# Attention weighing with the values as the moving operand in plain fp32, and the division by the row sums made before the result is turned back

## The edit

The result of the weighing has queries on partitions in place of head dimensions: the turned probabilities (128 keys x 128 queries) are the stationary operand, the values (128 keys x 64) the moving one, in plain fp32, in both groups. Group A keeps no remainders of probabilities or values, so of each item's two banks ScalarE evicts the first and VectorE the second. VectorE multiplies four items' result (128 x 256) by the reciprocal row sums, one per query; TensorE turns it by four transposes of 128 x 64 into bank 7; VectorE copies 64 x 512 from there to H. The four transposes that spread the reciprocals over a row, ScalarE's copy of the second half in group A, the addition of the two halves and the multiplication by the spread row go.

```diff
@@ TensorE
-            def norm_row(p, b):
-                pe.wait_ge(ri_ok, p * 6 + b + 1)
+            def out_turn(p, b):
+                pe.wait_ge(o_sum, p * 6 + b + 1)
                 pe.wait_ge(o_done, p * 6 + b + O_FREE)
                 for t in range(4):
-                    mm = nc.tensor.transpose(ps[:, RBANK, cols(t, P)], rinv[:, b % 2, t:t + 1].to_broadcast([P, P]),
-                                             ident[:, :])
+                    mm = nc.tensor.transpose(ps[0:DH, RBANK, cols(t, P)], ot[:, t, :], ident[:, :])
                 mm.then_inc(r_rdy, 1)
...
-                if kind == "B":
-                    for kb, kn, n in todo:
-                        mm = nc.tensor.matmul(ps[0:DH, PVBANK, at:at + queries], VF[s][0:kn, k0 // P + kb, 0:DH],
-                                              PF[0:kn, (m // 2) % 2, n, c0:c0 + queries],
-                                              start=kb == 0, stop=kb == todo[-1][0])
-                    return mm
                 for kb, kn, n in todo:
-                    for x in (PTH, PTL):
-                        mm = nc.tensor.matmul(ps[:, PVBANK, at:at + queries], VT[s][0:kn, k0 // P + kb, :],
-                                              x[0:kn, (m // 2) % 2, n, c0:c0 + queries],
-                                              start=(kb == 0 and x is PTH), stop=(kb == todo[-1][0] and x is PTL))
+                    mm = nc.tensor.matmul(ps[:, PVBANK, cols(m % 4, DH)], PF[0:kn, (m // 2) % 2, n, c0:c0 + P],
+                                          VF[s][0:kn, k0 // P + kb, :], start=kb == 0, stop=kb == todo[-1][0])
...
-                if kind == "A" and m % 2 == 1:
-                    mm = weigh(kind, p, (m - 3) // 4, m - 3, 2 * P)
-                    if m % 4 == 1:
-                        mm.then_inc(pv_done, 1)
-                if kind == "B" and m % 2 == 0:
-                    weigh(kind, p, (m - 2) // 4, m - 2, P)
-                    mm = weigh(kind, p, (m - 2) // 4, m - 1, P)
+                if m % 2 == 0:
+                    weigh(kind, p, (m - 2) // 4, m - 2)
+                    mm = weigh(kind, p, (m - 2) // 4, m - 1)
@@ ScalarE
-                turned(kind, p, m, 0)
-                if kind == "A":
-                    turned(kind, p, m, 1)
-                else:
-                    act.wait_ge(t_rdy[1], fills(kind, p, ("T", m)))
+                turned(kind, p, m)
+                act.wait_ge(t_rdy[1], fills(kind, p, ("T", m)))
...
-                if over and own == "A":
-                    out_copy(*over)
@@ VectorE
-                dve.wait_ge(t_hi[b], fills(kind, p, ("T", m)))
-                nc.vector.tensor_tensor(turned_dst(PTL, m, w, b), turned_src(b, len(split_blocks(w)[b])),
-                                        turned_dst(PTH, m, w, b).bitcast(F32), ALU.subtract).then_inc(t_free[b], 1)
+                dve.wait_ge(t_rdy[1], fills(kind, p, ("T", m)))
+                nc.vector.tensor_copy(turned_dst(PF, m, w, 1), turned_src(1, len(split_blocks(w)[1]))).then_inc(t_free[1], 1)
...
             def out(kind, p, b):
+                dve.wait_ge(pv_done, p * 6 + b + 1)
+                dve.wait_ge(ri_ok, p * 6 + b + 1)
+                at_least(dve, r_rdy, p * 6 + b)
+                v = ps[:, PVBANK, 0:4 * DH].rearrange("p (a c) -> p a c", c=DH)
+                nc.vector.tensor_tensor(ot[:], v, rinv[:, b % 2, :].unsqueeze(2).to_broadcast([P, 4, DH]),
+                                        ALU.mult).then_inc(o_sum, 1)
+            def out_rows(p, b):
...
                 dve.wait_ge(r_rdy, p * 6 + b + 1)
-                dst = H[rows, bass.ds(p, 1), cols(g)].rearrange("p a n -> p (a n)")
-                nc.vector.tensor_tensor(dst, osum[rows, :], ps[rows, RBANK, :], ALU.mult).then_inc(o_done, 1)
+                dst = H[cols(s, DH), bass.ds(p, 1), cols(g)].rearrange("p a n -> p (a n)")
+                nc.vector.tensor_copy(dst, ps[0:DH, RBANK, :]).then_inc(o_done, 1)
```

More of the change, by code:

```diff
@@ L205, in build @@
         osum = c("osum", [GT])
+        ot = c("ot", [4, DH])
         TE = [c(f"TE{s}", [14, GRID]) for s in range(2)]
@@ L822, in value_src, with block_at @@
             return ps[:, TBANK + b, 0:6 * DH].rearrange("p (a c) -> p a c", c=DH)
[L824 to L831, removed]
+        def block_at(kind, p, m, before, lag):
+            if m % 4 != lag % 4:
+                return None
+            if m >= lag:
+                return kind, p, (m - lag) // 4
+            return (before, p - 1, 5) if before else None
         LAP = 4
@@ L956, in turn, with weigh @@
                     mm.then_inc(t_rdy[b], 1)
-            def norm_row(p, b):
-                pe.wait_ge(ri_ok, p * 6 + b + 1)
+            def out_turn(p, b):
+                pe.wait_ge(o_sum, p * 6 + b + 1)
                 pe.wait_ge(o_done, p * 6 + b + O_FREE)
+                pe.sem_inc(pe_passed, 1)
                 for t in range(4):
-                    mm = nc.tensor.transpose(ps[:, RBANK, cols(t, P)], rinv[:, b % 2, t:t + 1].to_broadcast([P, P]),
-                                             ident[:, :])
+                    mm = nc.tensor.transpose(ps[0:DH, RBANK, cols(t, P)], ot[:, t, :], ident[:, :])
                 mm.then_inc(r_rdy, 1)
-            def weigh(kind, p, b, m, queries):
+            def weigh(kind, p, b, m):
                 s = b // 3
                 k0, w, _, _ = window(kind, m)
-                at = (m % 4) * P
-                pe.wait_ge(t_free[0], fills(kind, p, ("T", m + queries // P - 1)) + T_FREE)
-                pe.wait_ge(t_free[1], fills(kind, p, ("T", m + queries // P - 1)) + T_FREE)
+                pe.wait_ge(t_free[0], fills(kind, p, ("T", m)) + T_FREE)
+                pe.wait_ge(t_free[1], fills(kind, p, ("T", m)) + T_FREE)
                 at_least(pe, o_sum, p * 6 + b)
@@ L1010, in step @@
                     turn(kind, p, m)
-                if m >= 3 or kind == "B" and m == 2:
+                if m >= 2:
                     weigh_step(kind, p, m)
@@ L1014, in step @@
                     weigh_step(before, p - 1, m + ITEMS)
-                if i is not None and m % 4 == 3:
-                    norm_row(p, m // 4)
+                over = block_at(kind, p, m, before, 6)
+                if over:
+                    out_turn(*over[1:])
                 if m == V1_AT and kind == "B":
@@ L1026, in s2_tensor @@
             every_pair(pe, step)
+            out_turn(NPAIR - 1, 5)
         def s2_scalar(act):
             def values(kind, p, s):
[L1030 to L1036, removed]
+                act.wait_ge(t_rdy[0], fills(kind, p, ("V", s)))
+                nc.scalar.activation(VF[s][:, 0:6, 0:DH], value_src(0), ACT.Copy).then_inc(t_free[0], 1)
             def exps(kind, p, m):
@@ L1043, in exps, with turned @@
                                      accum_out=rsum[:, m:m + 1]).then_inc(e_done, 1)
-            def turned(kind, p, m, b):
+            def turned(kind, p, m):
                 _, w, _, _ = window(kind, m)
[L1049 to L1052, removed]
-                else:
[L1054 to L1061, removed]
+                act.wait_ge(t_rdy[0], fills(kind, p, ("T", m)))
+                src = turned_src(0, len(split_blocks(w)[0]))
+                nc.scalar.activation(turned_dst(PF, m, w, 0), src, ACT.Copy).then_inc(t_free[0], 1)
             def step(kind, p, i, m, before, after):
-                own = kind if m > 1 else before
-                over = read_out(kind, p, m, before, False)
                 if i is None:
                     return
-                turned(kind, p, m, 0)
-                if kind == "A":
-                    turned(kind, p, m, 1)
-                else:
-                    act.wait_ge(t_rdy[1], fills(kind, p, ("T", m)))
+                turned(kind, p, m)
+                act.wait_ge(t_rdy[1], fills(kind, p, ("T", m)))
                 if m + 2 < ITEMS:
@@ L1121, in values_low @@
             def values_low(kind, p, s):
[L1122 to L1129, removed]
+                dve.wait_ge(t_rdy[1], fills(kind, p, ("V", s)))
+                nc.vector.tensor_copy(VF[s][:, 6:12, 0:DH], value_src(1)).then_inc(t_free[1], 1)
             def row_max(kind, p, m):
@@ L1147, in row_max, with turned_low @@
                                                    accum_out=nmax[:, m:m + 1]).then_inc(m_done, 1)
-            def turned_low(kind, p, m, b):
+            def turned_low(kind, p, m):
                 _, w, _, _ = window(kind, m)
[L1152 to L1156, removed]
-                dve.wait_ge(t_hi[b], fills(kind, p, ("T", m)))
-                nc.vector.tensor_tensor(turned_dst(PTL, m, w, b), turned_src(b, len(split_blocks(w)[b])),
-                                        turned_dst(PTH, m, w, b).bitcast(F32), ALU.subtract).then_inc(t_free[b], 1)
+                dve.wait_ge(t_rdy[1], fills(kind, p, ("T", m)))
+                nc.vector.tensor_copy(turned_dst(PF, m, w, 1), turned_src(1, len(split_blocks(w)[1]))).then_inc(t_free[1], 1)
             def inverse(p, b):
```

(31 more changed lines are left out.)

## The program it belongs to

```python
# group A: grouped-query attention, 8 query heads, 2 key/value heads
sc = einsum('bqkgd,bskd->bkgqs', qblk, k) * scale
p  = softmax(sc, axis=-1)
o  = einsum('bkgqs,bskd->bqkgd', p, v)            # all 512 or 1024 keys

# group B: neighbourhood attention, one query grid row of 64 against 8 rows of keys
sc = einsum('bqhd,bikhd->bhqik', q_row, k_strip) * scale + bias
p  = softmax(where(col_ok, sc, -inf))
o  = einsum('bhqik,bikhd->bqhd', p, v_strip)
```

## The kernel as it stood

| | |
|---|---|
| time, median of 3 runs | 2370.15 us (2367.65 to 2370.65) |
| the profiled execution: its own time, its span | 2365.32 us, 2363.2 us |
| TensorE matmuls, share of the span | 2241.5 us, 95% |
| TensorE weight loads | 1830.9 us, 77% |
| VectorE | 1625.1 us, 69% |
| ScalarE | 800.8 us, 34% |
| group A, first score to first score of group B (L944) | 355.8 to 630.6 us |
| group B, first to last score (L944) | 630.7 to 871.7 us |

### Profiler output for the unedited kernel

How to read it: one execution, slowest core, us unless ns; L and a number is a source line. 1 busy time by engine, 2 the same in 40 slices (tenths; PEclk the granted TensorE clock), 3 DMA queues, 4 the chain that set the end, 5 groups by cost and what they waited for, 6 DMA issues and landing times.

```text
span 2363.2 us, 30378 instructions
## 1 busy us (share of the span) xinstructions
PE 2241.5 (95%) x11036; PEld 1830.9 (77%) x11036; DVE 1625.1 (69%) x2130; ACT 800.8 (34%) x1281; POOL 296.7 (13%) x184
## 2 busy tenths in 40 slices
PE   6999998999899998998999999999999999987996
PEld 4777886777787777877888888888888888866884
DVE  7687527888866655674777767777677776776545
ACT  5222106777654543132222221222212222135223
POOL 6101001000000011430000000000000000015101
PEclk9999999999999998999999999999999999999997
DMA  5213346110255503000101101001011010110102
GB/s 166 103 71 129 134 142 146 27 27 14 49 110 108 105 5 134 36 27 27 36 27 36 36 27 36 32 30 36 27 36 36 27 36 27 36 53 19 45 27 107
DMA packets 51020, 137.47 MB, mean 58 GB/s; under 512 B 20240, under 2 KB 20752, under 8 KB 50960
## 3 DMA queue, kind: packets, MB, share of 16 engines
q1 hardware_dynamic: 50096, 135.55, 19.1%
q10 hardware_dynamic: 864, 1.13, 0.1%
HBM read 105.99 MB, written 30.67 MB: 58 GB/s over the span
## 4 chain that ended last, share of the span: by engine, by line
PE 69%; issue 23%; DVE 4%; POOL 2%; ACT 1%; DMA 1%; SPq 0%; POOLq 0%; ACTq 0%; DVEq 0%
PE ps L297 23%; PE ps L298 22%; PE ps L299 22%; POOL acc_a L915 1%; DVE WL L293 1%; POOL acc_b L915 1%; DVE NL L629 1%; PE ps L485 1%; PE ps L480 1%; DVE NL L1735 1%; DVE NL L1416 1%; DMA raw<-in_w 0%; DVE H L1907 0%; PE ps L1246 0%; DMA ident<-in_ident 0%
## 5 line engine op out<-in xcount | busy, mean ns | idle before, releaser
L297 PE MATMUL ps<-NH,WH 128*128 128x512 f32 x1896 | 755.1, 398 | 43.8 <-DVE WL L293 30.6
L298 PE MATMUL ps<-NL,WH 128*128 128x512 f32 x1896 | 742.2, 391 | 0.0
L299 PE MATMUL ps<-NH,WL 128*128 128x512 f32 x1896 | 742.1, 391 | 0.0
L297 PEld LDWEIGHTS ps<-NH,WH 128*128 128x128 f32 x1896 | 358.9, 189 | 129.0 <-issue 36.1
L298 PEld LDWEIGHTS ps<-NL,WH 128*128 128x128 f32 x1896 | 358.7, 189 | 79.6 <-issue 6.0
L299 PEld LDWEIGHTS ps<-NH,WL 128*128 128x128 f32 x1896 | 358.2, 189 | 75.3
L1667 DVE TENSOR_TENSOR H<-H,ps 128x512 f32<-128x512 f32 x480 | 305.5, 684 | 104.6 <-PE ps L299 104.6
L274 POOL TENSOR_TENSOR raw<-raw,gains 128x1024 f32<-128x1024 f32 x78 | 156.3, 2008 | 1376.0 <-DMA raw<-in_w 1365.7
L289 ACT ACTIVATE WH<-raw 128x1024 fp32r<-128x1024 f32 x104 | 109.9, 1057 | 571.5 <-PE ps L299 545.5
L297 PE MATMUL ps<-MH,WH 128*128 128x512 f32 x504 | 198.3, 394 | 5.8 <-DVE H L1742 5.7
L298 PE MATMUL ps<-ML,WH 128*128 128x512 f32 x504 | 197.0, 391 | 0.0
(11 more groups left out here) (166 smaller groups left out, 2781.7 us busy)
## 6 DMA issues: line engine op xcount, KB each, us to landing
raw<-in_w SPq DMA_DIRECT2D x102, 512.0 KB, 3.2
xst<-in_xT SPq DMA_DIRECT2D x24, 256.0 KB, 3.5
H<-in_xT SPq DMA_DIRECT2D x8, 768.0 KB, 9.9
out_yT<-H SPq DMA_DIRECT2D x24, 256.0 KB, 2.1
qkh<-oqh SPq DMA_DIRECT2D x5, 768.0 KB, 3.3
qkl<-oql SPq DMA_DIRECT2D x5, 768.0 KB, 4.9
qkh<-obh SPq DMA_DIRECT2D x5, 768.0 KB, 3.5
qkl<-obl SPq DMA_DIRECT2D x5, 768.0 KB, 5.9
```

What stands on the lines that cost most here:

```text
L297: nc.tensor.matmul(out, wh, xh, start=first, stop=False)
L298: nc.tensor.matmul(out, wh, xl, start=False, stop=False)
L299: return nc.tensor.matmul(out, wl, xh, start=False, stop=last)
```

## On the chip

The edit cost 1.4% of the run time.

| | before | after |
|---|---|---|
| time, median | 2369.56 us (2367.65 to 2370.65, 4 runs) | 2402.2 us (2399.68 to 2405.11, 4 runs) |
| ratio, 95% interval | | 1.0141 [1.0128, 1.0153] |
| profiled execution: time, span | 2365.32, 2363.2 us | 2402.34, 2400.6 us |
| group A (first score to first score of B) | 274.9 us | 302.2 us |
| group B (first to last score) | 241.0 us | 242.4 us |

The kernel is 1.4% slower. Of the 37.4 us between the two profiled spans, 27.3 lie in group A.

The account below looks back on a forecast made before the run. TensorE was taken to bound both attention groups. Terms 61 - 27 - 3 - 6 gave +25 us, about +40 at a slower pace; +30 was taken, so 2400 us, 8 in 10 between 2376 and 2422.

Parts of the forecast that it names:

- Two instructions per block, at the pace of the load: Group A's weighing on TensorE: two instructions at 0.107 us, 0.21 us a block against 0.12; 640 blocks cost about 61 us more.
- the new way out: Turning the result back: four transposes replace four, costing TensorE nothing.
- the turns' wait for the remainder's eviction: Group A: turns wait 29.8 us for this eviction; about 27 us expected back once each bank is freed in one step.
- shorter ends of items: Group A: shorter ends of items give back perhaps 3 us.
- the weighing's term: Group B: a weighing instruction goes from 0.118 us to 0.107 or a little more; some 830 instructions save 4 us or so.
- the scaling's place: Group B: the later place of the scaling on VectorE may save 2 us more.
- The end of the stage: End of the attention stage: the turning back adds about half a microsecond of latency.
- The strongest way to the other side: Weighing at about 0.08 us a start: A costs 26 us, gets 30 back, B saves 30; about 2335 us; faster given 0.08.
- The sum: Whole kernel: 61 - 27 - 3 - 6 = +25 us, about +40 at a pace of 0.118; +30 taken.

## Looking back

### Why the prediction was right

**The main cause.** The time rose by 32.6 us (2369.56 to 2402.2 us) because group A's weighing costs TensorE two instructions for each block of 128 queries and 128 keys in place of one, and each of the two is paced by loading a 128x128 stationary tile. Before, one fp32r matmul of 256 moving columns served two such blocks for the high part and another for the remainder, so a block cost one start of 0.120 us; after, it costs two of 0.109 us on average. On 640 blocks that is 1280 x 0.109 - 640 x 0.120 = 63 us, of which 60 fall in group A's stretch and 3 in group B's, where A's last items are weighed. Group A gave 32 us of it back and grew from 274.9 to 302.2 us.

**Two instructions per block, at the pace of the load.** The prediction read from group B's 16 instructions for 8 blocks that a plain fp32 matmul is two, and that held. For the pace it read 0.10 us from eight fp32 matmuls with a 128x128 stationary tile and one moving column, took 0.107, which no row gives, and wrote +61 us, where 640 x (0.214 - 0.12) is 60. The 0.10 was read too low: only the first of these starts is short (0.03 us), the others are 0.111 us apart, and after the change the starts inside a run are 0.112 us apart. A short first start, of 0.05 us, brings the mean of 32 down to 0.109, so that 0.107 came out near although the reading behind it was off. By 0.10 the term would have been 51 us.

That the load sets the pace is shown from both sides. With half the stationary columns, at the same count and with half of the results left out, an instruction fell to 0.063 us on average (0.058 inside a run) and the kernel to 2326.8 us. With 128 in place of 64 moving columns it stayed at 0.109 us and the kernel at 2402.84 us. The Trainium skill (TensorE: Matmul & The Clock Gate, LDWEIGHTS (loading the stationary operand)) says that the load takes its number of columns divided by 1.2, in ns, however deep the contraction. By that rule, an estimate from the page, 128 columns are 107 ns and 64 are 53; the trace agrees to 5 ns, with 112 and 58 ns inside a run. With half the stationary columns the moving side of 64 columns may be as long as the load, and no run here tells which of the two sets those 58 ns.

**The operands' new roles and the new way out** cost TensorE nothing, as forecast for the way out: its stretches, with the turns of the values, took 27.4 us before and 27.7 after. The kernel with the remainders gone and the old roles and old way out took 2405.99 us, 1.0150 of before [1.0133, 1.0167], 3.8 us more than the full change; roles and way out were not changed one by one. There the moving side has 128 fp32 columns, and the starts inside a run are 0.109 us apart. The Trainium skill (FP8 and Floating Point Precision, TensorE Precision Notes) says that true fp32 makes four passes through the array. Four passes of 128 columns, one column a cycle at 2.4 GHz, are an estimate from the page of 0.213 us; the granted clock in that stretch was 1.00, and the trace agrees, with two instructions to a block and 0.219 us for both.

**What group A gets back.** The prediction took 27 us from the turns' wait for the remainder's eviction and 3 us for shorter ends of items, 30 in all, and the stage got back 60 - 27 = 32 us (before rounding). The split was off both ways. With both evictions put back the turns waited 29.9 us again and group A grew by 22.9 us, so a wait of 29.8 us was worth 23 and not 27. The rest is 9 us and not 3. Of these, 6 us lie at the turns (79.9 us before, 74.1 with both evictions put back) and 3 at the weighings, which took 76.4 us before where 608 starts of 0.120 us make 73.0. In the kernel before, the weight loads of the turns and the weighings had 16.4 us of waits that the trace puts on their own issue, and 2.5 us for the addition of the two halves of the result. That the 9 us come from there is read from the traces and was not isolated.

**Group B: the size of the weighing's term held, its reason did not, and the scaling's was not seen.** The stage was to become 6 us faster: 4 because a matmul that took 0.118 us would take 0.107 or a little more on some 830 instructions (all of that step would have been 9), and 2 because the scaling would stand in a better place. It took 242.4 us for 241.0. Group B's own weighing did fall, from 99.9 to 96.2 us. But no faster pace did it: the 0.118 us was the mean of a run of 16 whose starts, but for the ends, were 0.109 us apart already, and after the change they are 0.112. The gain stands at the ends of the runs, and is whole (1.89 to 1.70 us for 16) only where scores follow; it is 1.84 us where the turning back follows, and with the blocks that are 64 keys deep 20 instructions went only from 2.76 to 2.69 us. Against these 3.7 us stand 3.1 us for the last items of group A, whose dearer weighing falls in this stretch (7.1 us for 4.0) and which the prediction did not place there, and 2 us at everything else. That is the size of what the granted clock cost in this execution: 0.97 between 780 and 840 us, where it had been 1.00, some 1.8 us. So the 2 us for the scaling's place are not to be seen. The turns' loads wait for evictions for 19.0 us in place of 12.3, and no run isolates that.

**The end of the stage** was to cost half a microsecond. From the last score to the last sum of squares it took 13.8 us in place of 10.3, but that is a matter of this one execution. The last handover in the kernel after (timeline at 906 to 916 us) is this:

```profile
907.60 3.51 PE L978 MATMUL ps<-VF,PF 128*128 128x64 f32 x16
...
911.14 0.42 DVE L1127 TENSOR_TENSOR ot<-ps,rinv 128x256 f32<-128x256 f32 x1 [2.17 <-PE ps L978]
911.68 0.61 PEld L965 LDWEIGHTS ps<-ident,ot 128*64 128x64 f32 x4 [0.77 <-issue]
911.72 1.03 PE L965 MATMUL ps<-ident,ot 128*64 128x128 f32 x4 [0.61 <-DVE ot L1127]
912.78 0.69 DVE L1135 COPY H<-ps 64x512 f32<-64x512 f32 x1 [1.22 <-PE ps L965]
```

The weighing of the last 16 took 3.51 us: the granted clock, 1.00 in the same stretch before, was 0.63 from 901 to 916 us and 0.50 from 906 us on. The kernel with both evictions put back in group A has the same code here and kept a clock of 1.00:

```profile
935.09 1.90 PE L978 MATMUL ps<-VF,PF 128*128 128x64 f32 x16
...
937.02 0.42 DVE L1138 TENSOR_TENSOR ot<-ps,rinv 128x256 f32<-128x256 f32 x1 [0.60 <-PE ps L978]
...
938.23 0.68 DVE L1146 COPY H<-ps 64x512 f32<-64x512 f32 x1 [0.78 <-PE ps L965]
```

Scale, turn and copy take 1.9 us there, where copy and product took 1.4 us before (879.86 to 881.27), and the whole end 10.7 us for 10.3. With twice the moving columns, again at a clock of 1.00, it took 11.0 us. So the half microsecond held, and some 3 us are the clock's. Why it fell before the end of the stage in this execution, and not in those two, is open.

**The strongest way to the other side** was that the matmuls with their short moving side go at 0.08 us a start (the prediction also calls their loads narrow, but each of them is a full 128 columns). They did not; only with half the stationary columns did they go faster than 0.08, and that kernel is 1.8% faster than the one before, with half of the results left out.

**The sum** was +25 us by its terms, +40 with a slower pace, and +30 was taken; the time rose by 32.6. That it came so near owes something to luck. In the profiled executions group A grew by 27.3 us where +31 was forecast, group B by 1.4 where -6 was, and the end of the stage by 3.5 where 0.5 was named and left out of the sum: together 32.2 us, but some 5 of them are the lower clock of that execution. The two profiled spans differ by 5.2 us more, behind the attention stage and in code that did not change (1481.2 us before, 1486.4 after). In the four experiments that part took 1484.9 to 1487.6 us, and the profiled execution before was itself 4.2 us faster than the median of its kernel, so those 5 us are most likely its own and no work of the change. How the 32.6 us between the medians divide among the stages is therefore known only to some 5 us.

### What to carry to other kernels

Price a matmul by the larger of two terms, what its stationary tile takes to load and what its moving columns take to pass, and count the instructions first: plain fp32 makes two of one, and each of them loads the tile again. Making the small operand the moving one gains nothing when the other then has to be loaded in full each time; here 64 or 128 moving columns cost the same. Here remainders that are handled in fp32r with wide moving operands were cheaper on TensorE than plain fp32 without remainders, and what the other engines saved by dropping them was worth only the waits that they had caused.

Read a pace from the starts inside a run and the ends by themselves: the mean of a short run mixes the two. And compare the granted clock of two stretches before a difference of a few microseconds between them is explained.

### What the runs showed of the hardware

Inside a run of fp32 matmuls, at a granted clock of 1.00, the starts were this far apart:

| stationary columns | moving columns | start to start |
|---|---|---|
| 128 | 1 | 0.111 us |
| 128 | 64 | 0.112 us |
| 128 | 128 | 0.112 us |
| 64 | 128 | 0.109 us |
| 64 | 64 | 0.058 us |

So load and passage overlap all but fully, and the longer one counts. At a granted clock of 0.50 sixteen matmuls of 128 stationary and 64 moving columns took 3.51 us in place of 1.90.

The surprise is what stands at the ends of a run. In a run with 64 stationary and 128 moving columns, between tiles of 128 stationary ones, there are 0.16 us behind the first start and 0.20 us behind the last. A block that is only 64 keys deep has the same 0.20 us ahead of it and 0.16 us behind its first start, in both forms: a run of 20 instructions with such blocks among them takes 0.135 to 0.138 us each, where runs of full blocks take 0.106 to 0.118. The trace before shows the loads around them starting apart (columns: start, time, engine, line, operation, tile, count, and in brackets the idle time before):

```profile
875.10 0.19 PEld L979 LDWEIGHTS ps<-PF,VF 64*64 64x64 f32 x2 [0.17 <-issue]
875.46 0.85 PEld L979 LDWEIGHTS ps<-PF,VF 128*64 128x64 f32 x8 [0.17 <-issue]
876.48 0.19 PEld L979 LDWEIGHTS ps<-PF,VF 64*64 64x64 f32 x2 [0.17 <-issue]
876.84 0.42 PEld L955 LDWEIGHTS ps<-ident,PR 128*128 128x128 f32 x4 [0.17 <-issue]
```

At each change of depth in that kernel the next load starts only 0.17 us after the one before has ended; within a run of one depth the loads of a group follow without a gap. What holds them back no run here isolates.
